# A transformer layer on eight cores: the 16-step order of every engine's attention work is rearranged

## The edit

No matmul, copy or vector operation is added or left out. On TensorE the side work is laid on other steps (the probabilities-times-values products from steps 1, 5, 9, 13 to 1, 5, 8, 12; gates, projections, transposes and the router's product likewise; the router's product comes an iteration's end earlier). On ScalarE the copy of the transposed probabilities comes first in a step and the exponential last. On VectorE the projection's residual additions move from steps 12 and 13 to 10 and 11, and the reciprocal square root of the second norm goes from step 15 to step 13. On GpSimd the second norm's addition comes first in an iteration and its cast later. Every second transpose of the reciprocal denominators goes to bank 0 in place of bank 7.

```diff
@@ -802,8 +802,12 @@
                 pe_acc(ps[0][:], [(hTg[g % 4][:, k, c:c + 128], wq[:, k, half(j)]) for k in range(8)]).then_inc(s_qp, 1)
 
             def pe_KT(t):
+
                 pe.wait_ge(s_qd, 8 * t + 6)
-                bank0.use((s_qd, 8 * t + 8))
+                if t >= 2:
+                    bank0.readers += ((s_qd, 8 * t + 8),)
+                else:
+                    bank0.use((s_qd, 8 * t + 8))
                 for p in range(2):
                     i = pe.transpose(bank_b(0)[:, p * 128:(p + 1) * 128], qrot[:, 1024 + p * 128:1152 + p * 128], ident_b[:])
                 i.then_inc(s_qp, 1)
@@ -877,8 +881,12 @@
 
             def pe_rdT(P):
                 pe.wait_ge(s_rd, P + 1)
-                bank7.use((s_rds, P + 1))
-                pe.transpose(bank_b(7)[:, 0:128], rdhl[:], ident_b[:]).then_inc(s_rdp, 1)
+                if P % 2 == 0:
+                    bank0.use((s_rds, P + 1))
+                    pe.transpose(bank_b(0)[:, 256:384], rdhl[:], ident_b[:]).then_inc(s_rdp, 1)
+                else:
+                    bank7.use((s_rds, P + 1))
+                    pe.transpose(bank_b(7)[:, 0:128], rdhl[:], ident_b[:]).then_inc(s_rdp, 1)
 
             def pe_rb(P):
                 bank0.use((s_rbs, P + 1))
@@ -967,32 +975,40 @@
                             pe_S(n)
                         if 0 <= n - 3 < NH:
                             pe_PT(n - 3)
-                        if r % 4 == 1 and 0 <= n - 9 < NH:
-                            pe_pv((n - 9) // 4)
+                        if r in (1, 5) and it >= 1 and 4 * (it - 1) + 2 + r // 4 < 4 * NT:
+                            pe_pv(4 * (it - 1) + 2 + r // 4)
+                        if r in (8, 12) and rb_:
+                            pe_pv(4 * it + r // 4 - 2)
                         if q and r in (0, 2, 6):
                             pe_q(it + 2, (0, 2, 6).index(r))
-                        if q and r == 10:
-                            pe_KT(it + 2)
-                        if q and r == 14:
-                            pe_QT(it + 2)
-                        if 0 <= it - 7 < NT and r == 1:
-                            pe_route(it - 7)
                         if ra and r == 2:
                             pe_rdT(2 * it - 1)
                         if ra and r == 4:
                             pe_rb(2 * it - 1)
+                        if m and r == 3:
+                            pe_gb(it - 3, 0)
+                            pe_gb(it - 3, 1)
+                        if m and r in (4, 7):
+                            pe_pb(it - 3, (4, 7).index(r))
+                        if ro and r in (5, 7):
+                            pe_h2T(it - 6, (5, 7).index(r))
+                        if w and r in (9, 10):
+                            pe_wo(it - 5, r - 9)
                         if rb_ and r == 10:
                             pe_rdT(2 * it)
+                        if q and r == 10:
+                            pe_KT(it + 2)
+                        if m and r == 11:
+                            pe_gb(it - 3, 2)
+                            pe_gb(it - 3, 3)
                         if rb_ and r == 12:
                             pe_rb(2 * it)
-                        if m and r in (3, 4, 13, 14):
-                            pe_gb(it - 3, (3, 4, 13, 14).index(r))
-                        if m and r in (5, 7, 14, 15):
-                            pe_pb(it - 3, (5, 7, 14, 15).index(r))
-                        if ro and r in (7, 9):
-                            pe_h2T(it - 6, (r - 7) // 2)
-                        if w and r in (11, 12):
-                            pe_wo(it - 5, r - 11)
+                        if m and r in (13, 14):
+                            pe_pb(it - 3, r - 11)
+                        if q and r == 14:
+                            pe_QT(it + 2)
+                        if ro and r == 15:
+                            pe_route(it - 6)
                         if 0 <= n < NH:
                             pe_Z(n)
 
@@ -1111,36 +1127,36 @@
                     ro = 0 <= it - 6 < NT
                     for r in range(16):
                         n = 16 * it + r
-                        if 0 <= n - 1 < NH:
-                            act_exp(n - 1)
                         if 0 <= n - 3 < NH:
                             act_pte(n - 3)
                         if q and r in (1, 3, 7):
                             act_q(it + 2, (1, 3, 7).index(r))
                         if q and r == 7:
                             act_v(it + 2)
+                        if r == 1 and 0 <= 2 * it - 1 < 2 * NT:
+                            act_es(2 * it - 1)
+                        if 0 <= it - 7 < NT and r == 3:
+                            act_rexp(it - 7)
+                        if m and r == 4:
+                            act_gt(it - 3, 0)
+                            act_gt(it - 3, 1)
+                        if r == 5 and 0 <= 2 * it - 1 < 2 * NT:
+                            act_rbs(2 * it - 1)
+                        if ro and r in (6, 8):
+                            act_h2T(it - 6, r // 2 - 3)
+                        if r == 9 and 0 <= it < NT:
+                            act_es(2 * it)
+                        if w and r == 12:
+                            act_x1sq(it - 5)
+                        if r == 13 and 0 <= it < NT:
+                            act_rbs(2 * it)
+                        if m and r == 14:
+                            act_gt(it - 3, 2)
+                            act_gt(it - 3, 3)
                         if q and r == 15:
                             act_QT(it + 2)
-                        if r == 1 and 0 <= 2 * it - 1 < 2 * NT:
-                            act_es(2 * it - 1)
-                        if r == 9 and 0 <= it < NT:
-                            act_es(2 * it)
-                        if r == 5 and 0 <= 2 * it - 1 < 2 * NT:
-                            act_rbs(2 * it - 1)
-                        if r == 13 and 0 <= it < NT:
-                            act_rbs(2 * it)
-                        if m and r == 5:
-                            act_gt(it - 3, 0)
-                            act_gt(it - 3, 1)
-                        if m and r == 15:
-                            act_gt(it - 3, 2)
-                            act_gt(it - 3, 3)
-                        if w and r == 14:
-                            act_x1sq(it - 5)
-                        if ro and r in (8, 10):
-                            act_h2T(it - 6, r // 2 - 4)
-                        if 0 <= it - 7 < NT and r == 3:
-                            act_rexp(it - 7)
+                        if 0 <= n - 1 < NH:
+                            act_exp(n - 1)
 
 
             def dve_X(n):
@@ -1194,7 +1210,12 @@
                 dve.wait_ge(s_rdp, P + 1)
                 if P >= 1:
                     dve.wait_ge(s_rb, P)
-                dve.tensor_copy(out=rdT[:], in_=bank_b(7)[:, 0:128]).then_inc(s_rds, 1)
+                if P % 2 == 0:
+                    if P // 2 + 2 < NT:
+                        dve.wait_ge(s_qp, 5 * (P // 2 + 2) + 4)
+                    dve.tensor_copy(out=rdT[:], in_=bank_b(0)[:, 256:384]).then_inc(s_rds, 1)
+                else:
+                    dve.tensor_copy(out=rdT[:], in_=bank_b(7)[:, 0:128]).then_inc(s_rds, 1)
 
             def dve_y(P):
                 t, p = divmod(P, 2)
@@ -1260,9 +1281,11 @@
                 dve.wait_ge(s_xres, 16 * (t + 1))
                 dve.tensor_tensor(out=xres[:, half(h)], in0=ps[6 + h][:], in1=xres[:, half(h)], op=ALU.add).then_inc(s_x1, 1)
 
-            def dve_h2(t):
+            def dve_h2_rstd(t):
                 dve.wait_ge(s_x1q, t + 1)
                 dve_rstd(st2, 0, 1, sc=2)
+
+            def dve_h2(t):
                 dve.wait_ge(V.sem, V.n)
                 dve.scalar_tensor_tensor(out=h2f[:], in0=xres[:], scalar=st2[:, 1:2], in1=A2_bc[:], op0=ALU.mult,
                                          op1=ALU.mult).then_inc(s_h2s, 1)
@@ -1359,8 +1382,10 @@
                             dve_y(2 * it - 1)
                         if r == 14 and 0 <= it < NT:
                             dve_y(2 * it)
-                        if w and r in (12, 13):
-                            dve_x1(it - 5, r - 12)
+                        if w and r in (10, 11):
+                            dve_x1(it - 5, r - 10)
+                        if w and r == 13:
+                            dve_h2_rstd(it - 5)
                         if w and r == 15:
                             dve_h2(it - 5)
                         if 0 <= n < NH:
@@ -1397,6 +1422,8 @@
             def pool_h2(t):
                 pool.wait_ge(s_h2s, t + 1)
                 pool.tensor_tensor(out=h2f[:], in0=h2f[:], in1=B2_bc[:], op=ALU.add).then_inc(s_h2a, 1)
+
+            def pool_h2b(t):
                 pool.wait_ge(s_h2a, t + 1)
                 if t >= 1:
                     pool.wait_ge(s_h2, 16 * t)
@@ -1417,13 +1444,16 @@
                 for it in range(-2, NT + 8):
```

(7 more changed lines are left out.)

## The program it belongs to

```python
# tokens 4096, D 1024, 16 heads of 64 on 4 KV heads, blocks of 128, window 128, 256 context keys
qh, kh = rope_2d(q), rope_2d(k)
# per block of 128 queries: the block before, its own, the one after, and the context
s_loc = einsum('bqkrd,bskd->bkrqs', qn, kn) * scale          # masked to |i-j| <= 128
s_ctx = einsum('bqkrd,bskd->bkrqs', qn, k_ctx) * scale
logits = concatenate([s_loc, s_ctx], -1)
m = maximum(max(logits, -1), sink)
p = exp(logits - m)
denom = sum(p, -1) + exp(sink - m)
y_b = einsum('bkrqs,bskd->bqkrd', p / denom, concatenate([vn, v_ctx]))
g_a, g_b = split(sigmoid(gates + b_merge_gate), 2)
merged = g_a * (y_a @ w_proj_a) + g_b * (y_b @ w_proj_b)
x = x + g1 * (merged @ w_out)
h2 = modulate(rmsnorm(x, norm2_g), sh2, sc2)
aff = softmax(h2 @ w_router)                                  # 16 experts
...
x = x + g2 * expert_choice_ffn(h2, ...)
```

## The kernel as it stood

| what | value |
|---|---|
| median of 3 runs | 4183.65 us (4176.15 to 4299.53) |
| profiled execution, its own time | 4176.65 us |
| span of its slowest core | 4175.4 us (cores 4131.4 to 4175.4) |
| TensorE, matmul | 3307.1 us busy, 79% |
| VectorE | 1755.7 us busy, 42% |
| ScalarE | 1493.9 us busy, 36% |
| GpSimd | 715.7 us busy, 17% |
| share of the chain that ended last | TensorE 64%, VectorE 11%, issue 11%, DMA 7%, ScalarE 5% |

### Its profile

The page is one execution under the profiler, slowest core; times in us unless marked ns, Lnnn a source line. Parts: engine busy times, 40 slices in busy tenths (PEclk is TensorE's granted clock), DMA queues, the critical chain, the costliest instruction groups (busy, mean ns, idle before and its releaser), DMA issues.

```text
span 4175.4 us, 65178 instructions; the slowest of 8 cores (4131.4 to 4175.4 us)
## 1 busy us (share of the span) xinstructions
PE 3307.1 (79%) x19224; PEld 1834.0 (44%) x19545; DVE 1755.7 (42%) x5330; ACT 1493.9 (36%) x3038; POOL 715.7 (17%) x724
## 2 busy tenths in 40 slices
PE   4769999467777777777777762799999999999980
PEld 4335444134455555555555541344444444444430
DVE  0024444256666666667666643322222222122215
ACT  0044453156666666666666520211111111111103
POOL 1000000111122222222222120112311123111200
PEclk9979999679999999999999885799999999999995
DMA  9646654642333333333332126589999999999949
GB/s 190 195 117 116 136 112 94 152 80 38 75 78 73 73 78 86 74 73 73 81 79 65 42 74 131 111 162 178 174 187 183 184 179 172 185 176 186 178 67 311
DMA packets 272645, 523.87 MB, mean 125 GB/s; under 512 B 18816, under 2 KB 172336, under 8 KB 260784
## 3 DMA queue, kind: packets, MB, share of 16 engines
q0 software_dynamic: 189952, 268.31, 42.5%
q1 hardware_dynamic: 80288, 234.30, 17.1%
q10 hardware_dynamic: 2064, 17.06, 1.1%
HBM read 634.03 MB, written 170.13 MB: 193 GB/s over the span
## 4 chain that ended last, share of the span: by engine, by line
PE 64%; DVE 11%; issue 11%; DMA 7%; ACT 5%; DVEq 1%; ACTq 0%; POOL 0%; SPq 0%; POOLq 0%
PE ps L132 54%; DMA s_wblk<-w_ada 2%; DVE s_nm L1168 2%; PE ps L861 2%; ACT s_PT L1019 2%; DVE s_S L1162 2%; PE ps L874 2%; DMA s_xin<-acc_s 1%; DMA s_h2f<-w_out 1%; ACT s_P L1006 1%; DMA y<-s_xin 1%; PE ps L854 1%; PE ps L1794 1%; PE ps L354 1%; DVE s_st L121 1%
## 5 line engine op out<-in xcount | busy, mean ns | idle before, releaser
L132 PE MATMUL ps<-s_xeT,s_wgu 128*128 128x512 bf16 x4012 | 886.3, 380 | 27.8 <-DVE s_xeT L1854 19.5
L1006 ACT ACTIVATE s_P<-s_S,s_nm 128x640 bf16<-128x640 f32 (+1 forms) x512 | 421.2, 823 | 573.0 <-DVE s_nm L1168 541.6
L132 PEld LDWEIGHTS ps<-s_xeT,s_wgu 128*128 128x128 bf16 x4096 | 400.3, 98 | 508.7 <-issue 32.0
L1876 DVE TENSOR_TENSOR s_hTm<-ps,s_sg 128x512 bf16<-128x512 f32 x256 | 177.0, 692 | 735.9 <-PE ps L132 632.1
L132 PE MATMUL ps<-s_wd,s_hTm 128*128 128x512 bf16 x1999 | 457.7, 379 | 18.8 <-DVE s_hTm L1876 16.2
L861 PE MATMUL ps<-s_ident_b,s_P 128*128 128x128 bf16 x2528 | 239.1, 228 | 276.8 <-ACT s_PT L1019 275.5
L1846 ACT ACTIVATE s_sg<-ps 128x512 f32<-128x512 f32 x256 | 152.8, 597 | 784.7 <-PE ps L132 767.1
L1019 ACT ACTIVATE s_PT<-ps 128x640 bf16<-128x640 bf16 (+1 forms) x512 | 347.5, 679 | 6.5 <-PE ps L861 6.1
L861 PEld LDWEIGHTS ps<-s_ident_b,s_P 128*128 128x128 bf16 x2528 | 170.3, 101 | 368.9 <-issue 357.1
L1162 DVE TENSOR_SCALAR_CACHE_REDUCE s_S<-ps 128x256 f32<-128x256 f32 x512 | 215.3, 421 | 277.2 <-PE ps L854 276.2
L132 PEld LDWEIGHTS ps<-s_wd,s_hTm 128*128 128x128 bf16 x2048 | 194.7, 98 | 236.9 <-issue 23.7
(11 more groups left out here) (255 smaller groups left out, 4866.3 us busy)
## 6 DMA issues: line engine op xcount, KB each, us to landing
wu_s<-w_exp_up POOLq DMA_DIRECT2D x64, 1024.0 KB, 13.0
s_wgu<-wu_s SPq DMA_DIRECT2D x64, 1024.0 KB, 10.6
s_wgu<-w_exp_gate POOLq DMA_DIRECT2D x64, 1024.0 KB, 48.5
s_wd<-w_exp_down POOLq DMA_DIRECT2D x32, 2048.0 KB, 40.4
s_wblk<-w_ada SPq DMA_DIRECT2D x12, 2048.0 KB, 10.9
s_xt<-x SPq DMA_DIRECT2D x32, 512.0 KB, 12.3
maT_s<-s_maT SPq DMA_DIRECT2D x64, 256.0 KB, 3.1
s_mau<-maT_s SPq DMA_DIRECT2D x32, 512.0 KB, 4.9
```

The source lines that it names most:

```text
L132: inst = pe.matmul(out, l, r, start=(i == 0), stop=(i == n - 1))
L1006: act.activation(out=Ps[n % 3][:, 0:w], in_=Ss[n % 3][:, 0:w], func=AF.Exp, scale=-1.0, bias=nm[t % 2][:, h:h + 1], accum_out=den[t % 2][: ...
L1876: dve.tensor_tensor(out=hTm[:, fc, :], in0=ps[ring_bank(ex, 2 * fc + 1)][:], in1=sg[(16 * ex + fc) % 3][:], op=ALU.mult).then_inc(s_prod, 1)
```

## Measured

The kernel now needs 6.7% less time.

| | before | after |
|---|---|---|
| median of 10 runs each | 4293.34 us (4167.17 to 4541.5) | 3975.79 us (3872.57 to 4231.85) |
| ratio after / before | | 0.933, 95% interval 0.924 to 0.942 |
| profiled execution, its own time | 4176.65 us | 3869.23 us |
| span of its slowest core | 4175.4 us | 3867.7 us |
| mean tile period in the steady part of attention | 49.9 us | 40.1 us |

The tile period is the mean distance between two starts of GpSimd's second-norm addition from 1040 to 1900 us. It is the cleanest number here: over the eight cores it is 49.6 to 49.9 us before and 40.1 to 40.3 us after.

A forecast was written before the change was run, and what follows sets the result against it. No engine is full; a loop through ScalarE's late copy bounds attention's 49.97 us tile. Of at most 8.4 + 1.6 = 10 us, 6 us over about 31 tiles is 186 us: 4183.65 - 186 gives 3998 us, between 3915 and 4110.

The forecast's parts named there:

- The cause of TensorE's idle time: Attention, TensorE: probability transposes wait for ScalarE's copy of the transpose before, late behind an exponential awaiting VectorE's maximum; 8.4 us per tile.
- The reason why last is better than first: Context logits, maximum, exponential, copy, next transpose: copy ahead of exponential closes this loop over three steps instead of two.
- The clock: Output projection after a long gap: eight matmuls at half clock span 3.62 us; about 1.6 us per tile lost.
- The discount from 10 to 6 us: Attention tile: VectorE's steps stay uneven and fuller engines meet more often, so 6 us of 10 was counted on.
- the most to be had: Attention tile: upper limit of the gain, 8.4 us of copy wait + 1.6 us of clock = 10 us per tile.
- the range: Whole kernel: time predicted between 3915 and 4110 us, around 3998 us.
- VectorE's long step: VectorE's normalisation: splitting it and freeing the reciprocal's row (3.1 us per tile of VectorE waiting) helps; reciprocal square root stays in one step.
- The meeting of fuller engines: Attention: with every engine fuller, they and VectorE's uneven steps meet more often; a reason for counting on 6 us of 10.
- The way to a slower kernel: ScalarE's last exponentials wait behind copies awaiting TensorE, maxima buffers free late, VectorE stalls: period 2 us longer, 4245 us; slower 0.03.

## Looking back

### Why the forecast had the direction right and the size too small

The main cause of the gain: on ScalarE, which runs in order, the operation that waits for VectorE's maximum (the exponential) now stands behind every copy that TensorE waits for. With this reordering alone in the kernel before, the tile period fell from 49.9 to 44.9 us and TensorE's wait for the copy of the transposes from 67.4 to 2.2 us in 400 us. All other moves together, without it, gave 2.4 us. The whole change gave 9.8 us per tile, of which 2.4 us come only when both parts are there, and the median core of die 0 went from 4150 to 3868 us.

**The cause of TensorE's idle time, right.** The prediction said that TensorE lost 8.4 us per tile to the copy of the transposed probabilities, late because an exponential that waits for a maximum stood ahead of it. After the change that wait is 0.15 us per tile. Putting the exponential first again in the new kernel brought it back (59.9 us in 400 us) and took the period to 47.5 us.

**The reason why last is better than first, half right.** The prediction told of one loop that closes over two steps and is stretched to three by putting the copy ahead. With the exponential right behind the copy and ahead of ScalarE's other work, this loop is as long as in the new kernel, yet the period was 44.3 us, not 40.1. TensorE then waited 1.3 us in 400 us for the copy of the transposes, but 42.3 us, 4.7 per tile, for ScalarE's copies out of PSUM banks 0 and 6, which hold TensorE's side work. The loop through the transposes and these copies are both held by an exponential that waits, and keeping the second group ahead of it is worth 4.2 us per tile. The prediction did not have it.

**The clock, right in kind and too small.** The prediction put 1.6 us per tile down to half-clock matmuls behind a gap, from one output projection of 3.62 us. The other half of that projection, listed with seven matmuls, spans 1.89 us, and so do eight in the new kernel, so the difference is 1.73 us. And the projection was not all that ran at half clock. Three slices of 2 us of the kernel before, then one of the new kernel inside its output projection (the third number from the end is the granted clock, the number behind the comma TensorE's busy time):

```profile
1536.00:1538.00 2.00, 0.70 (x6) 0.63 (x7) 1.82 (x10) 2.00 (x5) 0.00 (x0) 0.50 1.24 207
1538.00:1540.00 2.00, 2.00 (x6) 0.67 (x5) 0.04 (x1) 1.04 (x3) 0.00 (x0) 0.50 0.82 135
1540.00:1542.00 2.00, 2.00 (x8) 0.85 (x7) 0.26 (x1) 0.00 (x0) 0.00 (x0) 0.50 0.00 0
```

```profile
1522.00:1524.00 2.00, 2.00 (x16) 1.19 (x15) 1.90 (x8) 1.93 (x5) 0.68 (x1) 1.00 0.65 241
```

0.50 is the 1.2 GHz level and 1.00 is 2.4 GHz. From 1528 to 1534 us, before the clock fell, TensorE was busy for 3.47 of 6 us. In the new kernel no 2 us slice from 1500 to 1544 us is below 1.00. The Trainium skill, page "TensorE: Matmul & The Clock Gate", section on the HAM clock gate, says that the gate follows how busy the array has recently been; the two traces agree. TensorE's busy time per tile, for the same matmuls, fell from 39.2 to 36.4 us, by about 2.8 us. The kernels with only part of the gain (ScalarE's order alone, the exponential first again, the exponential second) still dipped to about 0.50 once between 1500 and 1544 us, so the clock is a bonus that came whole with the full change.

**The discount from 10 to 6 us, wrong.** This is the step that made the forecast too small. The prediction named 8.4 + 1.6 = 10 us as the most to be had, took 4 off because fuller engines would meet more often, and counted on 6, that is 186 us and a time of 3998 us. The period fell by 9.8 us. TensorE's waits for VectorE did grow, as the discount said, but by 2.4 us, from 1.0 to 3.3 us per tile, and the clock gave 2.8 us and not 1.6. TensorE's busy time from 1400 to 1800 us, before and after:

```profile
1400.00:1800.00 400.00, 314.01 (x2378) 207.87 (x2417) 272.25 (x974) 249.80 (x536) 89.26 (x92) 0.94 0.35 76
```

```profile
1400.00:1800.00 400.00, 362.80 (x3028) 253.55 (x3027) 349.29 (x1215) 310.77 (x666) 111.75 (x115) 0.99 0.45 95
```

Per tile its idle time fell from 10.7 to 3.7 us and its busy time by 2.8, together 9.8. That this lies so near the 10 is partly luck: the wait for the copy gave 8.3 us and the clock 1.2 more than was thought, a wait for ScalarE's copy of the transposed queries went (0.7), and the new waits for VectorE took 2.4 back; about 0.4 us is in no wait that the profile names. The discount of 4 us had no row behind it. The rows left room for a period near 40 us (VectorE was busy for 33.6 us and ScalarE for 30.9 us of 50), but did not say what the fuller VectorE would take back. The "most to be had" was no bound either: with GpSimd's addition made short, the period is 38.6 us, 11.3 below that of before.

That the median of all ten runs, 3975.79 us, lies inside the range and 22 us from the forecast is luck too. The kernel before, run beside it, had a median of 4293.34 us and not the 4183.65 us from which the forecast started. The ratio of 0.933 on 4183.65 us is 3903 us, a gain of 281 us and not 186, and just under the low end of 3915 us.

**VectorE's long step, mis-sized.** The prediction counted the splitting of VectorE's normalisation among the things that help and then feared the step that was left. Moving the reciprocal square root back beside the long multiplication cost 0.9 us per tile in the trace and nothing that the span shows. VectorE's wait for the sink exponential, 3.1 us per tile, did go, but not because the reciprocal's row was freed: it went with ScalarE's order alone, and with the exponential first again it returned whole (24.9 us in 400 us).

**The meeting of fuller engines, real, with a cause that was not named.** It was expected between VectorE's uneven steps and TensorE, and it came there, as 2.4 us more of waits. But a good part of them has its cause between VectorE and GpSimd: an addition of 2.35 us on GpSimd, free before because VectorE was idle at that moment, now holds a 0.22 us VectorE operation for 2.06 us. Shortening the addition cut TensorE's wait for the context logits from 14.0 to 4.0 us in 400 us and gave 1.5 us per tile and 52 to 65 us on the kernel. Putting GpSimd's order back did not help: the addition then held another VectorE operation for 1.91 us, TensorE waited 2.6 us per tile for the reciprocals behind it, and a tile took 40.9 us.

**The way to a slower kernel, did not happen.** Exponentials at the end of the step were to wait behind copies that wait for TensorE and so leave VectorE without a free buffer. The first half came: ScalarE's copy of the transposes waits for TensorE 21.6 us in 400 us, 2.2 us per tile. The second did not: in these 400 us of the new kernel VectorE waits nowhere for ScalarE, and it is 87.4% busy against 67.3%.

What stays open: how the 4.8 us between ScalarE's order alone (44.9) and the full change (40.1) divide among the even spread of TensorE's side work over the steps, the bank for the reciprocal row and VectorE's earlier additions. Taken back singly, the reciprocal square root and GpSimd's order cost 0.9 and 0.8 us; the spread was not tried alone with the new order.

### What to carry to other kernels

On an engine that runs in order, put first what others wait for and whose inputs are ready, and last what itself waits; judge every operation behind the waiting one, not only the one on the loop you have drawn (here the second group was worth 4.2 us of 40). When each engine's busy time fits well below the new period, do not take a round discount off the measured wait: price what the fuller engine will take back (here 2.4 us per tile) and what the clock gives in the whole dip (here 2.8 us), each from rows. And look at what ran for free in the idle time that you remove: it may collide with something.

### What the hardware showed that was not expected

A VectorE operation on one column per partition was held until a GpSimd operation on SBUF tensors ended: 2.06 us against 0.22, ending within 0.01 us of it. The first VectorE operation held was a scalar-tensor-tensor with two SBUF inputs, and in the kernel with GpSimd's old order a tensor-tensor of 8 columns was held for 1.91 us. The Trainium skill, page "SBUF — State Buffer", section "SBUF: two separate sides", says that VectorE and GpSimd share one port pair as "an **exclusive lock**, not a bandwidth split", taken for the whole instruction, and that a VectorE operation with two SBUF inputs needs it against a GpSimd operation that reads SBUF; the traces agree. A copy of VectorE's out of PSUM beside such GpSimd work kept its length (0.54 us at 1505.59, with GpSimd's rotation running from 1505.61 in the kernel after). The held time is booked as busy time: the 512 small operations of this group sum to 217.8 us after and 155.8 us before, though their work is the same, so 62 us more of this group is waiting. Other small operations were held less than before, for instance the 64 that form the low part of the reciprocals (22.7 us before, 12.8 after), and VectorE's busy time as a whole rose by 16.9 us.
